# A transformer layer with 32 experts: K weights by head, all transposed input copied by VectorE, combinations inside the next expert's products, 71 expert copies

**Trace summary.** The page is one execution under the profiler, slowest core; times in us unless marked ns, Lnnn a source line. Parts: engine busy times, 40 slices in busy tenths (PEclk is TensorE's granted clock), DMA queues, the critical chain, the costliest instruction groups (busy, mean ns, idle before and its releaser), DMA issues.

```text
span 2161.6 us, 33129 instructions; the slowest of 8 cores (2140.7 to 2161.6 us)
## 1 busy us (share of the span) xinstructions
PE 1918.9 (89%) x13084; PEld 1038.6 (48%) x13084; DVE 870.2 (40%) x1348; ACT 470.6 (22%) x718; POOL 262.5 (12%) x496
## 2 busy tenths in 40 slices
PE   3799899899999999999996689888989899899886
PEld 1344454475444444444565345455544455554452
DVE  3521011121172220222244246655556555566655
ACT  4754003695242011010131011011111011111010
POOL 0000001000110011101110111111111111111110
PEclk9999989999999999999986899999999999999999
DMA  9899968999999999999999999999999999999995
GB/s 267 193 117 118 117 107 119 127 127 117 153 117 153 138 137 137 137 168 214 133 124 143 158 198 220 218 217 215 212 215 213 213 215 210 218 210 219 219 216 189
DMA packets 69989, 374.83 MB, mean 173 GB/s; under 512 B 9456, under 2 KB 9584, under 8 KB 53488
## 3 DMA queue, kind: packets, MB, share of 16 engines
q0 software_dynamic: 63216, 334.56, 92.9%
q1 hardware_dynamic: 6624, 38.16, 5.4%
HBM read 620.18 MB, written 87.03 MB: 327 GB/s over the span
## 4 chain that ended last, share of the span: by engine, by line
PE 66%; DMA 18%; DVE 8%; issue 4%; ACT 3%; POOL 1%; DVEq 0%; ACTq 0%; SPq 0%; POOLq 0%
DMA arena<-wx 13%; PE ps L644 10%; PE ps L747 6%; PE ps L765 6%; PE ps L792 6%; PE ps L674 5%; PE ps L490 5%; PE ps L659 5%; PE ps L471 4%; PE ps L806 4%; DVE arena L1240 4%; PE ps L525 3%; DMA arena<-wb 2%; PE ps L560 2%; PE ps L696 2%
## 5 line engine op out<-in xcount | busy, mean ns | idle before, releaser
L806 PE MATMUL ps<-arena 128*128 128x512 bf16 x1024 | 261.8, 377 | 68.7 <-DVE arena L1240 37.6
L1240 DVE TENSOR_TENSOR arena<-arena,ps 128x1024 f32<-128x1024 f32 x256 | 303.4, 1217 | 22.7 <-PE ps L806 8.5
L765 PE MATMUL ps<-arena 128*128 128x512 bf16 x1024 | 229.2, 381 | 23.6 <-DMA arena<-wx 20.3
L747 PE MATMUL ps<-arena 128*128 128x128 bf16 x4096 | 240.6, 220 | 0.0
L747 PEld LDWEIGHTS ps<-arena 128*128 128x128 bf16 x4096 | 232.8, 98 | 0.3 <-issue 0.2
L644 PE MATMUL ps<-arena 128*128 128x512 bf16 x1024 | 222.9, 380 | 0.4 <-ACT arena L905 0.3
L409 POOL DMA_DIRECT2D arena<-wx x234 | 125.0, 544 | 798.7 <-PE ps L792 375.0
L806 PEld LDWEIGHTS ps<-arena 128*128 128x128 bf16 x1024 | 83.9, 96 | 241.7 <-issue 177.8
L765 PEld LDWEIGHTS ps<-arena 128*128 128x128 bf16 x1024 | 99.8, 98 | 147.7 <-issue 29.9
L644 PEld LDWEIGHTS ps<-arena 128*128 128x128 bf16 x1024 | 100.2, 98 | 121.9 <-issue 2.3
L792 PE MATMUL ps<-arena 128*128 128x512 bf16 x512 | 127.3, 406 | 32.1 <-DMA arena<-wx 24.1
(11 more groups left out here) (177 smaller groups left out, 1901.9 us busy)
## 6 DMA issues: line engine op xcount, KB each, us to landing
arena<-wx POOLq DMA_DIRECT2D x234, 512.0 KB, 18.6
wb<-wx POOLq DMA_DIRECT2D x75, 1024.0 KB, 33.4
arena<-wb POOLq DMA_DIRECT2D x75, 1024.0 KB, 22.6
arena<-wd POOLq DMA_DIRECT2D x104, 512.0 KB, 20.4
arena<-xo SPq DMA_DIRECT2D x16, 1024.0 KB, 15.3
arena<-xp SPq DMA_DIRECT2D x8, 1024.0 KB, 21.2
out<-arena SPq DMA_DIRECT2D x8, 1024.0 KB, 5.9
arena<-g1B SPq DMA_DIRECT2D x1, 1024.0 KB, 10.7
```

Source lines behind the costliest of these rows:

```text
L747: t = e.matmul(psG[:, cc * 128:(cc + 1) * 128], h2[:, j, c_ * 128:(c_ + 1) * 128], Sm[:, j, :], start=(j == 0), stop=(j == 7))
L765: t = e.matmul(ps[:, bank, :], XeT[ex % 2][:, c_, :], w3[:, k, :], start=(c_ == 0), stop=(c_ == 15))
L806: t = e.matmul(ps[:, 2 * hf + nn, :], SgT[x % 8][:, j, :], Yb[x % 4][:, n * 512:(n + 1) * 512], start=(q == 0), stop=(q == 1))
L1240: e.tensor_tensor(out=x1[:, j, hf * 1024:(hf + 1) * 1024], in0=x1[:, j, hf * 1024:(hf + 1) * 1024], in1=psf(2 * hf, 2), op=ALU.add).then_i ...
```

**Old kernel.**

| what | value |
|---|---|
| median of 3 runs | 2169.0 us (2168.76 to 2315.21) |
| the profiled execution | 2163.22 us, span of its slowest core 2161.6 us |
| PE, DVE, ACT busy | 89%, 40%, 22% of the span |
| granted TensorE clock of the eight cores | 0.962 to 0.970 |
| DMA, whole span | 374.83 MB moved, 173 GB/s; HBM read 620.18 MB |
| DMA, 1404 to 2052 us | 213 to 219 GB/s in stretches of 108 us |
| PE busy, 54 to 108 us | 41.76 us |
| PE busy, 1188 to 1296 us | 76.60 us |
| PE busy, 1404 to 2052 us | 95.6 to 98.0 us in each stretch of 108 us |

**Computes.**

```python
h = rms_norm(x, norm1_g)
z = h @ w_in                                  # u, v, q, k, va, forget, gates
y_fox = forgetting_attention(q, k, va, f_logit, ...) @ w_proj_fox   # q, k normed per head of 128
y_sgu = chunked_sgu(u, v, ...) @ w_proj_sgu
x = x + (g_sgu * y_sgu + g_fox * y_fox) @ w_out
h2 = rms_norm(x, norm2_g)
# eid, w_top: two experts of 32 for each token, with their weights
y[tok] += w_top * ((silu(xi @ w_g[e]) * (xi @ w_u[e])) @ w_d[e])    # w_g, w_u 2048x512, w_d 512x2048
x = x + y
```

**Patch.** The K weights lie by head in DRAM and each quarter of the first unit has a semaphore of its own, so that a K product waits for its head alone; the first quarter no longer waits for x. VectorE copies both halves of the transposed tiles, and ScalarE's squares are issued ahead of the statistics of a later x tile. The tiles j = 5 of experts 4, 6, 8 and 10 are no longer copied to bfloat16; they are loaded from float32. With 71 copies none is left for expert 1. A combination's units stand between the gate and up matmuls of the next expert, one after each four of them; VectorE's additions stand between the one-hot rows; the last pair's 16 units stand at the end (before, 16 in expert 30 and 16 in expert 31). The one-hots for the gather are made one expert earlier.

```diff
-CONV = [(ex, j) for ex in range(2, 32) for j in ((1, 3, 5) if ex == 31 or (ex >= 4 and ex % 2 == 0) else (1, 3))]
+CONV = [(ex, j) for ex in range(2, 32) for j in ((1, 3, 5) if ex == 31 or (ex >= 12 and ex % 2 == 0) else (1, 3))]
...
+            return slot16[u % 3], s_w16[u % 3], 64 * (u // 3 + (1 if u % 3 else 0))
...
-            2: [(s_qk, 8), (s_qk, 10), (s_qk, 12), (s_qk, 14)],
+            2: [(s_qk, 11), (s_qk, 13), (s_qk, 15)],
...
         def slices(ex):
-            out = []
-            if ex == NEXP - 2:
-                out = [(ex // 2 - 1, j) for j in range(8)]
-            elif ex == NEXP - 1:
-                out = [(ex // 2, j) for j in range(8)]
-            elif ex >= 2:
-                t0 = (ex % 2) * 4
-                out = [(ex // 2 - 1, j) for j in range(t0, t0 + 4)]
-            return out
+
+            if ex < 2:
+                return []
+            if ex == NEXP:
+                return [(NEXP // 2 - 1, j) for j in range(8)]
+            return [(ex // 2 - 1, (ex % 2) * 4 + j) for j in range(4)]
 
         def slice_end(ex, hf):
 
-            return 16 * (ex // 2 - 1) + 2 * (7 if ex == NEXP - 2 else (ex % 2) * 4 + 3) + hf + 1
+            return 8 * (ex - 1) + hf - 1
...
-                    if u == 0:
+                    if u == 0 and q:
                         e.wait_ge(s_xs[q], 16)
-                    e.dma_start(out=dst[:, q * 2048:(q + 1) * 2048], in_=wd_d[u][:, q * 2048:(q + 1) * 2048]).then_inc(s_w16[u % 3], 16)
+                    e.dma_start(out=dst[:, q * 2048:(q + 1) * 2048], in_=wd_d[u][:, q * 2048:(q + 1) * 2048]).then_inc(s_w16[u % 3] if u else s_wk[q], 16)
...
             for n in range(32):
-                w3, s_w, v = w16(U_K + n // 16)
-                if n % 16 == 0:
-                    e.wait_ge(s_w, v)
                 hh, tg = n % 4, (n // 4) % 4
+                w4 = w16(U_K + n // 16)[0].rearrange("p k n -> p (k n)").rearrange("p (h k n) -> p h k n", h=4, k=16)
+                if n < 4:
+                    e.wait_ge(s_wk[n], 16)
+                elif n == 16:
+                    e.wait_ge(w16(U_K + 1)[1], w16(U_K + 1)[2])
                 if n < 16 and hh == 0:
-                    e.wait_ge(s_hTa, 4 * tg + 4)
-                    e.wait_ge(s_hTd, 4 * tg + 4)
+                    e.wait_ge(s_hTd, 8 * tg + 8)
                 if n >= 4:
                     e.wait_ge(s_qkd, n - 3)
                 for k in range(16):
-                    t = e.matmul(ps[:, n % 4, :], w3[:, k, hh * 128:(hh + 1) * 128], hTs(k, tg * 512, 512), start=(k == 0), stop=(k == 15))
+                    t = e.matmul(ps[:, n % 4, :], w4[:, hh, k, :], hTs(k, tg * 512, 512), start=(k == 0), stop=(k == 15))
...
-                elif ex >= 4:
-                    e.wait_ge(s_acc, slice_end(ex - 2, hf))
+                elif ex == 2:
+                    e.wait_ge(s_Y0 if hf == 0 else s_Y1, 1)
                 else:
-                    e.wait_ge(s_Y0 if hf == 0 else s_Y1, ex - 1)
+                    e.wait_ge(s_acc, slice_end(ex - 1, hf))
...
+                units = [(pair, j, hf) for pair, j in slices(ex) for hf in range(2)]
                 e.wait_ge(s_Xe, 2 * ex + 2)
                 for j in range(4):
                     w3 = w8buf(ex, j).rearrange("p (k n) -> p k n", k=8)
@@ -763,7 +762,10 @@
                     for k in range(8):
                         c_ = (j % 2) * 8 + k
                         t = e.matmul(ps[:, bank, :], XeT[ex % 2][:, c_, :], w3[:, k, :], start=(c_ == 0), stop=(c_ == 15))
-                    t.then_inc(s_gu, 1)
+                        if k == 7:
+                            t.then_inc(s_gu, 1)
+                        if k % 4 == 3 and units:
+                            combine(ex, *units.pop(0))
...
-            def combine(ex, pair, j):
-                for hf in range(2):
-                    if j % 4 == 0:
-                        e.wait_ge(s_Y0 if hf == 0 else s_Y1, ex + 1)
-                    k = 16 * pair + 2 * j + hf
-                    if k >= 2:
-                        e.wait_ge(s_acc, k - 1)
-                    for nn in range(2):
-                        n = hf * 2 + nn
-                        for q in range(2):
-                            x = 2 * pair + q
-                            t = e.matmul(ps[:, 2 * hf + nn, :], SgT[x % 8][:, j, :], Yb[x % 4][:, n * 512:(n + 1) * 512], start=(q == 0), stop=(q == 1))
-                    t.then_inc(s_cm, 1)
+            def combine(ex, pair, j, hf):
+                if j % 4 == 0:
+                    e.wait_ge(s_Y0 if hf == 0 else s_Y1, ex)
+                k = 16 * pair + 2 * j + hf
+                if k >= 2:
+                    e.wait_ge(s_acc, k - 1)
+                for nn in range(2):
+                    n = hf * 2 + nn
+                    for q in range(2):
+                        x = 2 * pair + q
+                        t = e.matmul(ps[:, 2 * hf + nn, :], SgT[x % 8][:, j, :], Yb[x % 4][:, n * 512:(n + 1) * 512], start=(q == 0), stop=(q == 1))
+                t.then_inc(s_cm, 1)
...
-                for pair, j in slices(ex):
-                    combine(ex, pair, j)
+            for pair, j in slices(NEXP):
+                for hf in range(2):
+                    combine(NEXP, pair, j, hf)
...
-            def hT_act(i):
-                e.wait_ge(s_tp1, 2 * i + 1)
-                e.activation(out=hTall(i)[:, 0:8, :], in_=ps[:, 6, :].bitcast(BF16).rearrange("p (k n) -> p k n", n=128), func=AF.Copy).then_inc(s_hTa, 1)
-
-            def qk_act(m, bank):
+            def qk_square(m, bank):
                 u = m % 2
                 e.wait_ge(s_qk, m + 1)
                 if m >= 2:
                     e.wait_ge(s_qss, m - 1)
                 e.activation(out=tsq[u], in_=ps[:, bank, :], func=AF.Square).then_inc(s_qsq, 1)
+
+            def qk_rstd(m):
...
-                hT_act(i)
             for m in range(32):
-                if m < 12:
-                    if m < 10:
-                        stats(m + 6)
-                    if m:
-                        qk_act(m - 1, (m - 1) % 4)
-                    hT_act(m + 4)
-                else:
-                    qk_act(m - 1, (m - 1) % 4)
-            qk_act(31, 3)
+                if m:
+                    qk_square(m - 1, (m - 1) % 4)
+                if m < 10:
+                    stats(m + 6)
+                if m:
+                    qk_rstd(m - 1)
+            qk_square(31, 3)
+            qk_rstd(31)
...
             def hT_dve(i):
-                e.wait_ge(s_tp1, 2 * i + 2)
-                e.tensor_copy(hTall(i)[:, 8:16, :], ps[:, 7, :].bitcast(BF16).rearrange("p (k n) -> p k n", n=128)).then_inc(s_hTd, 1)
+                for half in range(2):
+                    e.wait_ge(s_tp1, 2 * i + half + 1)
+                    e.tensor_copy(hTall(i)[:, 8 * half:8 * half + 8, :], ps[:, 6 + half, :].bitcast(BF16).rearrange("p (k n) -> p k n", n=128)).then_inc(s_hTd, 1)
...
             xnorm(0)
             for i in range(4):
+                hT_dve(i)
                 xnorm(i + 1)
-                hT_dve(i)
             e.wait_ge(s_cst, 80)
             e.tensor_scalar(maskX, ones_f, par[:, 1:2], -1.0e6, ALU.mult, ALU.mult).then_inc(s_cdve, 1)
             for m in range(32):
+                if m < 12:
+                    hT_dve(m + 4)
+                if m:
+                    K_out(m - 1)
                 if m < 11:
                     xnorm(m + 5)
-                if m:
-                    K_out(m - 1)
-                if m < 12:
-                    hT_dve(m + 4)
             K_out(31)
...
-            def onehots(ex):
+            def onehot_Sm(ex):
                 if ex:
                     e.wait_ge(s_ga, 2 * ex)
                 for j in range(8):
                     t = e.tensor_scalar(Sm[:, j, :], iota_f, posm[:, j, ex:ex + 1], None, ALU.is_equal)
                 t.then_inc(s_Sm, 1)
-                if ex:
+
+            def onehot_Sg(ex, j):
+                if ex and j == 0:
                     e.wait_ge(s_sgt, ex)
-                for j in range(8):
-                    t = e.tensor_scalar(Sg[:, j, :], iota_f, posm[:, j, ex:ex + 1], gate[:, j, ex:ex + 1], ALU.is_equal, ALU.mult)
-                t.then_inc(s_Sg, 1)
+                t = e.tensor_scalar(Sg[:, j, :], iota_f, posm[:, j, ex:ex + 1], gate[:, j, ex:ex + 1], ALU.is_equal, ALU.mult)
+                if j == 7:
+                    t.then_inc(s_Sg, 1)
...
+            def add_out(pair, j, hf):
+                e.wait_ge(s_cm, 16 * pair + 2 * j + hf + 1)
+                e.tensor_tensor(out=x1[:, j, hf * 1024:(hf + 1) * 1024], in0=x1[:, j, hf * 1024:(hf + 1) * 1024], in1=psf(2 * hf, 2), op=ALU.add).then_inc(s_acc, 1)
+
+            onehot_Sm(0)
+            for j in range(8):
+                onehot_Sg(0, j)
             XeT_out(0, 0)
             XeT_out(0, 1)
+            onehot_Sm(1)
             for ex in range(NEXP):
-                if ex + 1 < NEXP:
-                    onehots(ex + 1)
```

(44 more changed lines are left out.)

**Outcome.** Run time went down by 1.4%.

The changed kernel takes 2137.2 us (median of 4 runs), the kernel before beside it 2179.17 us (4 runs). The ratio is 0.9864 with a 95% interval of 0.9824 to 0.9905: 1.4% faster, about 30 us. A second comparison gave 0.9860 (0.9844 to 0.9875). The forecast was 2145 us. The two medians are of all runs, while the ratio is of the fast ones alone: the slowest run of either kernel (2305.19 and 2315.21 us), in which one die ran at a lower clock, is left out of it.

What follows compares the result with a forecast made beforehand. The full DMA queue was taken to bound the expert stage, almost level with TensorE's waits for VectorE, and ScalarE the start. Terms -20, +11, -8 and -8 summed to -25 us, about 2145 us, range 2105 to 2170.

Steps and rivals of the forecast that it cites:

- The queue is full: Expert stage: DMA queue 102.1% busy, so interleaved combinations turn TensorE's 68.7 us idle into waits for weights, gaining almost nothing.
- That limit counts bytes read: Expert stage: written rate swings between about 160 GB/s (float32 tiles) and 310 (bfloat16), as a limit on bytes read would.
- Without the three copies in expert 1: First experts: TensorE waits 20.3 us for weights at the gate product; dropping three copies issued in expert 1 gives about -20 us.
- Four more float32 tiles: Expert stage: four tiles read as float32 cost the full queue 2.8 us more each, so +11 us.
- The last two experts: Last two experts: loads run out, and eight units moved from a bare row into the products save about 8 us.
- The start: Kernel start: ScalarE sets 6.2 us per x tile; without its copy VectorE needs about 5.5, so -8 us over twelve tiles.
- A copy out of PSUM takes VectorE about 1.2 us: Kernel start: two VectorE copies of about 1.2 us each, with 2.36 scaling and 0.7, make about 5.5 us a tile.
- The possible loss: Expert stage: slots free over 16 us instead of 7, queue empty about 1 us per expert; +30 +11 -20, near 2185 us.
- the queue go faster when asked sooner: Fast side: if the DMA queue could go faster when asked sooner, up to 60 us more would come back, near 2090 us.

**Why the time came out as it did.**

The change makes the kernel 1.4% faster, about 30 us, and the main cause is the load on the DMA queue, not the new order of TensorE's work in the experts: on one chip the whole change stands at 0.9860 of the time before, the same kernel with the 75 old copies at 0.9930, so that the four copies fewer (and the later issue of those among the K products) are worth 15 us, give or take 5: half of the gain. The new start alone (K weights by head, all copies out of PSUM by VectorE, squares ahead of statistics) stands at 0.9946, or 12 us, also give or take 5, so which of the two is larger is not shown. The interleaved combinations bring what is left, 3 us by these ratios with an uncertainty of some 6; by the length of the expert stage they bring 6 us (971.1 against 965.1 us with 75 copies).

The steps of the forecast of 2145 us, one by one:

- *The queue is full, so the interleaving turns idle time into waits for weights and gives almost nothing in the steady part.* Right. In the expert stage (from the gather of expert 0's tokens to the end) TensorE's waits for VectorE fell from 65.8 to 8.6 us and those for loads rose from 49.2 to 111.6 us (medians of the cores). From expert 11 to 30 the kernel took 559.8 us before and 560.8 after, and in the comparisons on one chip 563.2 to 565.6 us with the combinations inside or outside and with 71 or 75 copies. With half of every float32 tile left unread, the same stretch took 540.6 us in the old kernel and 504.8 in the changed one, and all that follows expert 1 took some 72 us less: where the bytes don't limit, the interleaving is worth that much.
- *That limit counts bytes read.* The numbers bear it out. From expert 12 on an expert reads on average 2.5 copied tiles of 1.05 MB and 3.5 float32 tiles of 2.10 MB, 9.97 MB in 29.7 us, or 335 GB/s. In experts 2 to 11 it is 10.5 MB in 31.3 us with 71 copies and 10.1 MB in 30.0 us with 75, again 335 and 336 GB/s. The Trainium skill, *HBM Reference*, section *Specifications (TRN2)*, gives about 358 GB/s as a core's share when both cores of a pair stream. That is 6 to 7% above what this kernel draws; whether the memory or the queue sets the rate was not tried.
- *Without the three copies in expert 1: -20 us.* The down product of expert 1 starts 17.9 us earlier than before (64.5 and 46.6 us after the first gather, with which the expert stage begins), and with nothing changed but the copies 22.8 us earlier (69.1 and 46.3).
- *Four more float32 tiles: +11 us.* Measured +12.2 us between experts 1 and 11 (298.4 before, 310.6 after), and the same with nothing changed but the copies (300.8 and 313.0).
- *The last two experts: -8 us.* Measured -9.5 us (33.5 before, 24.0 after, between the last two down products).
- *The fourth copy was not in the sum.* It stood among the K products, and with it gone and the other three issued later the dense stages are 7 us shorter (980.2 against 972.9 us). Nearly all of that is TensorE's wait for the weights of the gated unit's v, 7.6 us in the one and 0.2 in the other. The forecast had treated the queue as a limit of the expert stage alone, though the share of DMA time was 0.84 to 0.97 in the first 324 us too.
- *The start: ScalarE loses its copy, VectorE sets the pace with 5.5 us for each tile in place of 6.2, over twelve tiles -8 us.* This is the step that failed. The last K product starts 20 us earlier (199.0 to 179.1 us). Over the twelve K products between the transposes the gain is 9.8 us, near the forecast (79.0 us before, 69.2 after). But 8.4 us come before the first K product (45.4 to 37.0 us), for which the sum has no term: it waited for ScalarE's copies and for all K weights, and with either of the two put back it starts 6.5 to 7.2 us later. The pace too hung on more than the copy. From the 5th to the 13th K product each takes 5.4 us in place of 6.6, and with that copy alone put back on ScalarE it is 6.0. The other half is left to the new order, ScalarE's squares ahead of a later tile's statistics, which was not run alone. In all, that copy put back moves the last K product by 8 us, and the K weights by rows again by 4.
- *A copy out of PSUM takes VectorE about 1.2 us.* It takes 0.69 us, since the source is bfloat16, and the trace of before had it. The Trainium skill, *VectorE: DVE Perf Modes*, section *Why PSUM operands drop a tier*, says this of a source in PSUM: double rate at best, and single for float32. The trace agrees: 0.69 us against 1.22 us for 1024 elements. So VectorE's own work for a tile is 4.5 us and not 5.5. The pace came out at 5.4 us with the waits between its instructions, so its nearness to the forecast is luck. ScalarE's copy cost more than its own 1.01 us, since it stood in order behind the statistics of an x tile that had not landed: up to the first K product TensorE waited 23.3 us for it on core 3, and in the changed kernel 14.9 us for VectorE in its place.
- *Nothing of the start's gain would be lost later* was silently assumed. The new start alone brought the K products forward by 19 us and the whole kernel by only 12. TensorE then waited 6.0 us (median) for the weights of the gated unit's v, where it had waited 1.0 us; they share the queue with the copies, and with a copy fewer that wait is 0.2 us.

So the sum of -25 us came near the 30 us measured with two errors in it: a start sized at less than half of what it does to its own stage, and dense stages taken to be free of the queue, which cost the start a part and gave the fourth copy its worth. That they left so little between them is luck. The possible loss, by a queue that runs empty as the slots come free later, did not come about: from expert 11 to 30 only 1 us was lost (its terms +30, +11 and -20 would have given 2190 us, not 2185). Nor did the queue go faster when asked sooner: from 1500 to 2050 us it moved 215 GB/s before and 214 to 215 after.

**What to carry to other kernels.**

Where the waits of a stage are put down to one engine while its DMA queue moves the same bytes per second in every stretch, work out the bytes read for one round and divide by the round's time; if that rate is the same for rounds with different loads, reordering the engines moves only the name of the wait. A copy that is to save bytes later must itself go through the queue at a time when nothing waits behind it; here one that stood in the way cost between 7 and 8 us and saved 3. In an engine's in-order stream, an instruction that another engine waits for should not stand behind one that waits for a load.

**What the runs showed of the hardware that was not expected.**

- The busy share of the DMA engines doesn't tell a limit by itself. In the changed kernel with half tiles it is still 100.3% from 1600 to 1665 us, at 167 GB/s and with TensorE almost free of waits, against 102.1% at 217 GB/s with whole tiles. What told the limit was the run with fewer bytes.
- VectorE takes 0.69 us to copy 1024 bfloat16 elements of each partition out of PSUM, and ScalarE 1.01 us; for float32 in PSUM it is 1.22 us on VectorE and 1.02 us on ScalarE.
- Within one run, of the changed kernel with the K weights by rows, the granted TensorE clock differed from core to core: 0.81 on core 0 and 0.98 on core 3 in the same 100 us of the K products; the last K product came at 200.6 us on the one and at 180.1 us on the other.
